# Hybrid encoder block on eight cores: gate and up weights waited for apart, w_out in quarters, first sigmoids ahead of the last attention copies, final norm one tile behind

## The chip, the cores and the metric

The kernel is one program that runs on all 8 cores of one Trainium2 chip. Each core computes one of the 8 sequences of the batch and does not talk to the others; all of them read the same kind of weights from HBM at about the same time. The metric is the device time in microseconds (us) of the slowest core. The engines are named as in the profile: PE (TensorE, matrix products; PEld is its weight load), DVE (VectorE), ACT (ScalarE), POOL (GpSimd), SP (SyncE). Nearly all weights are loaded by DMAs that POOL issues.

## The reference, cut to what matters

```python
x = x + 0.5 * swiglu(rmsnorm(x, ffn1_norm), ...)       # (silu(h @ w_gate) * (h @ w_up)) @ w_down
h = rmsnorm(x, mix_norm)
proj = h @ w_in
y_na = neighbourhood_attention(...) @ w_br_na
y_diff = rmsnorm(differential_attention(...)) * (1 - lam_init) @ w_br_diff
y_mem = memory_attention(...) @ w_br_mem
g = sigmoid(h @ w_gate + b_gate)                         # three gates of 1024 channels
x = x + (g[0] * y_na + g[1] * y_diff + g[2] * y_mem) @ w_out
x = x + 0.5 * swiglu(rmsnorm(x, ffn2_norm), ...)
return rmsnorm(x, final_norm)
```

One sequence has 2048 tokens of 1024 channels, the feed-forward width is 2816, weights arrive in float32 and are cast to bfloat16 by the DMA.

## The kernel before, in words

The order of the work on each engine is written out by hand, one function for each engine and stage, and semaphores tie the engines together. `x` stays on the chip (`xs`, 16 tiles of 128 tokens), and so does its transposed normed copy `hT`. The stages, in order of time on PE, are: first feed-forward (`pe_ffn`, s=1), keys and values of the memory, memory attention, merge 0, neighbourhood attention (`pe_na`), merge 1, differential attention (`pe_df`), merge 2, output projection (`pe_out`), second feed-forward (s=2).

**Feed-forward.** The 22 columns of 128 channels come in 11 pairs, in four groups. POOL loads for each pair a gate slice and an up slice (`pool_ffn_pair`, 512 KB each as the profile counts them) into one of three slots. A unit of PE work is one column and 512 tokens: 8 matmuls of the gate (L392), then 8 of the up (L401); ACT applies silu (L433), DVE multiplies (L452). In the first group of s=1 the first two pairs feed units 0 to 3, and pair 2 feeds unit 4 and 5; between the units PE also transposes the next tokens' normed tiles (L315), which ACT scales (L256) and DVE copies to `hT` (L319). The `x` of these tokens is loaded by the same queue between pair 1 and pair 2. After a group come the down products: 32 jobs of 512 columns (L420), each added to `xs` by DVE (L466), in two PSUM banks.

**Merges.** A merge works on 8 columns by 4 blocks of 512 tokens. For each of the 32 steps PE computes a gate product (`pe_gate`, 8 matmuls, L688), three steps ahead, and a branch product (`output` in `pe_merge`, 4 matmuls, L701). ACT makes the sigmoid (`act_merge`, L719), DVE multiplies and adds (L727, L730). Gate products rotate over three PSUM banks, so gate product 3 waits for sigmoid 0. The first three gate products of merges 1 and 2 stand at the end of the attention before them, ahead of the last transposes (L789, L1099), whose copy (ACT L856, DVE L1197) completes `oT`, the input of the branch products. POOL loads a column's `w_gate` (L677, 256 KB) and branch weights (L680, 128 KB) into one of two slots, as soon as the slot's former column is used up. In merge 2, POOL issues the whole of `w_out` (L1384, 2048 KB) behind column 4.

**Last attention block.** After the last exponentials DVE reduces the block (L1174 to L1187), ACT computes logarithm and exponential for its norm (L1132, L1134), DVE scales (L1191), PE transposes (L1099), DVE copies (L1197). ACT's functions need a table in place; `ACT_TABLE_LOAD` brings another one.

**Final norm.** In the last group of s=2 ACT computes for each tile t the square sum and the reciprocal root (L1230, L248, L250; for tile 15 in two halves, L1236 to L1243). DVE's `dve_final` (L1252; L1257 for the halves of tile 15) writes the scaled tile into one of four output buffers, and SP stores it. `dve_final(t - 3)` stands behind the additions of tile t, and the last three at the end of the program.

Of the kernel before, what the change touches and what calls it, by code (L numbers as in the profile page):

```python
# [30 lines left out]
    + ["n1_hb0", "table"]  # L31
    + [f"f{s}_{k}" for s in (1, 2) for k in ("w0", "w1", "w2", "wd0", "wd1", "gate", "up", "silu", "glu", "down", "x")]
    + [f"m_{k}" for k in ("ss", "ln", "rstd", "nb", "tr", "nT", "k", "mk", "vp", "mv", "one",
# [65 lines left out]
def build_nc():  # L99
# [134 lines left out]
    with contextlib.ExitStack() as es:  # L234
# [109 lines left out]
        def pool_ffn_pair(e, s, wg_d, wu_d, pi):  # L344
            sl = pi % 3
            if pi >= 3:
                e.wait_ge(sm[f"f{s}_up"], pair_done(pi - 3))
            e.dma_start(out=wgs[s][sl], in_=kpn(wg_d[:, pi * 256:(pi + 1) * 256])).then_inc(sm[f"f{s}_w{sl}"], 16)
            e.dma_start(out=wus[s][sl], in_=kpn(wu_d[:, pi * 256:(pi + 1) * 256])).then_inc(sm[f"f{s}_w{sl}"], 16)

# [24 lines left out]
        def pe_ffn(e, s):  # L375
            for gi, grp in enumerate(GROUPS):
                ncg, c0, u0 = 2 * len(grp), 2 * grp[0], units_before(gi)
                for i, (cl, n) in enumerate(ffn_units(gi)):
# [4 lines left out]
                    if n == 0 and cc == 0:  # L383
                        e.wait_ge(sm[f"f{s}_w{sl}"], 32 * (pi // 3 + 1))
                    if u == 0 and s == 2:
# [9 lines left out]
                    if s == 1 and gi == 0 and n < 3 and cl == 5:  # L395
                        pe_norm_tile(e, 1, 4 * n + 6)
                        pe_norm_tile(e, 1, 4 * n + 7)
                    if u >= 2:
                        e.wait_ge(sm[f"f{s}_glu"], u - 1)
# [43 lines left out]
        def dve_ffn(e, s):  # L443
            for gi in range(4):
# [15 lines left out]
                for t in range(NT):  # L460
# [7 lines left out]
                    if s == 1 and gi == 3 and t >= 4:  # L468
                        dve_norm_tile(e, 2, t - 4, 8)
                    if s == 2 and gi == 3 and t >= 3:  # L470
                        dve_final(e, t - 3)

# [221 lines left out]
        def pe_merge(e, b, branch_ready):  # L694
# [12 lines left out]
            for i in range(32):  # L707
                if i + 3 < 32:
                    pe_gate(e, b, i + 3)
                if i == 0:  # L710
                    branch_ready()
                output(i)

        def act_merge(e, b):
            for i in range(32):
                bcol = 32 + GIDX[b] * 8 + i // 4
                if i >= 4:
                    e.wait_ge(sm["g_y"], 32 * b + i - 3)
                e.activation(out=sigs[b][i % 4], in_=bk(3 + i % 3), func=AF.Sigmoid, bias=par[:, bcol:bcol + 1]  # L719
                             )._wait_ge(sm["g_gp"], 32 * b + i + 1).then_inc(sm["g_sig"], 1)  # L720
# [128 lines left out]
        def act_na(e):  # L849
# [10 lines left out]
            for i in range(64):  # L860
# [8 lines left out]
                if i < 48 and i % 16 >= 8:  # L869
                    c = i % 16 - 8  # L870
                    bias(i // 16 + 1, 672 * c, 672 * c + 672)
            e.wait_ge(sm["a_s"], 65)
            turned(15, bk(2)[:, 0:256])
# [135 lines left out]
        def pe_df(e):  # L1009
# [110 lines left out]
            for U in range(256):  # L1120
# [4 lines left out]
                jobs(U)  # L1125
            for i in range(3):
                pe_gate(e, 2, i)
            job_t(16)

        def act_df(e):  # L1130
# [6 lines left out]
            for U in range(256):  # L1137
# [4 lines left out]
                if blk and kt == 6:  # L1142
                    block_end(blk)
            block_end(16)

# [113 lines left out]


        def pe_out(e):
            e.wait_ge(sm["wout"], 16)
            for i in range(32):
# [42 lines left out]
        def act(e):  # L1306
# [7 lines left out]
            act_mem(e)  # L1314
            act_merge(e, 0)
            act_na(e)
            act_merge(e, 1)
            act_df(e)
            act_merge(e, 2)
            for t in range(NT):  # L1320
# [4 lines left out]
        def dve(e):  # L1325
# [13 lines left out]
            dve_ffn(e, 2)  # L1339
            for t in range(13, 16):  # L1340
                dve_final(e, t)

        def pool(e):
# [36 lines left out]
            for c in range(2, KD):  # L1380
                pool_merge(e, 2, c)
                if c == 4:
                    e.wait_ge(sm["d_job"], JOB["T", 16] + 1)
                    e.dma_start(out=wout, in_=kpn(wout_d[:, :])).then_inc(sm["wout"], 16)  # L1384
            pool_ffn(e, 2, w2g, w2u, w2d)
# [65 lines left out]
```

## Time and profile before

| | us |
|---|---|
| median of the runs | 1848.05 (1847.68 to 1848.41) |
| profiled execution, its own time | 1850.33 |
| span of its slowest core (core 4) | 1848.8 |
| spans of the eight cores | 1842.6 to 1848.8 |
| PE busy in that span | 1770.8 (96%) |

The profile is that of core 4. All rows are in us from the start of its span unless a column is marked ns. A row of the timeline gives start, duration, engine, line and operation, count, and in brackets the idle time before it with what ended that. The sum of the prediction is made in the profiled execution; its own time is 2.3 us above the median.

### The profile page before, as it was taken

The page shows a single profiled execution, that of the slowest core. Times are in us where ns is not written, and L with a number is a line of the kernel's source. Part 1 is how long each engine was busy: PE and PEld are TensorE (multiplying, and loading weights), DVE is VectorE, ACT ScalarE, POOL GpSimd, SP SyncE. Part 2 cuts the span into 40 slices and gives each one's busy share as a digit, 9 for nine tenths or more (in the row PEclk, how much of TensorE's full clock was granted, in tenths as well). Part 3 has the DMA queues.
Part 4 walks back from the last instruction along what each step waited for, and adds up shares of the span by engine and source line. Part 5 has one row for each costly group of instructions (what it writes and reads, how often), then busy time and mean ns, then how long its engine had stood idle before and what let it go on. Part 6 is the DMA issues. An engine that isn't in the chain of part 4 may idle for free.

```text
span 1848.8 us, 29273 instructions; the slowest of 8 cores (1842.6 to 1848.8 us)
## 1 busy us (share of the span) xinstructions
PE 1770.8 (96%) x11890; PEld 936.1 (51%) x12096; DVE 814.7 (44%) x1401; ACT 728.0 (39%) x1052; POOL 139.2 (8%) x164
## 2 busy tenths in 40 slices
PE   5999999999999999989999999998999999999997
PEld 2444444444554457653567777653454444444443
DVE  2333342422743268864454445444552333424228
ACT  4520111021743347742577777852361101110125
POOL 2010000000010101301100000001100100000000
PEclk9999999999999999999999999999999999999999
DMA  9461424413172625715110100115610603133004
GB/s 216 97 78 14 43 38 46 57 24 28 20 65 24 56 27 55 68 14 52 13 18 2 19 2 2 18 15 74 77 32 15 89 3 48 33 46 57 1 1 183
DMA packets 149058, 81.88 MB, mean 44 GB/s; under 512 B 90240, under 2 KB 137632, under 8 KB 148928
## 3 DMA queue, kind: packets, MB, share of 16 engines
q0 software_dynamic: 145344, 67.71, 30.7%
q1 hardware_dynamic: 3584, 12.29, 1.9%
q8 instruction: 100, 1.64, 0.4%
q14 instruction: 30, 0.25, 0.0%
HBM read 133.00 MB, written 8.39 MB: 76 GB/s over the span
## 4 chain that ended last, share of the span: by engine, by line
PE 88%; DMA 4%; ACT 3%; DVE 2%; issue 2%; POOL 1%; DVEq 0%; SPq 0%; ACTq 0%; POOLq 0%
PE P L420 17%; PE B L392 16%; PE P L688 8%; PE P L401 8%; PE B L401 8%; PE B L1061 6%; PE B L701 4%; PE P L1043 4%; PE B L774 2%; PE B L780 2%; DMA R<-ffn_w_up 2%; DMA R<-w_gate 2%; PE B L573 1%; PE B L1274 1%; PE P L1274 1%
## 5 line engine op out<-in xcount | busy, mean ns | idle before, releaser
L433 ACT ACTIVATE R<-B 128x512 f32<-128x512 f32 x176 | 105.0, 597 | 699.0 <-PE B L392 698.9
L392 PE MATMUL B<-hT,R 128*128 128x512 bf16 x1378 | 333.2, 382 | 12.7 <-DMA R<-ffn_w_up 10.2
L420 PE MATMUL P<-R 128*128 128x512 bf16 x1380 | 310.5, 379 | 3.0 <-issue 0.7
L1139 ACT ACTIVATE R<-P 128x1024 bf16<-128x1024 f32 x256 | 254.9, 1023 | 59.6 <-PE P L1043 38.7
L392 PEld LDWEIGHTS B<-hT,R 128*128 128x128 bf16 x1408 | 137.6, 98 | 177.9 <-issue 16.3
L466 DVE SCALAR_TENSOR_TENSOR xs<-P,xs 128x512 f32<-128x512 f32 x256 | 176.8, 691 | 112.9 <-PE P L420 112.2
L420 PEld LDWEIGHTS P<-R 128*128 128x128 bf16 x1408 | 132.2, 97 | 175.4 <-issue 28.9
L688 PE MATMUL P<-hT,R 128*128 128x512 bf16 x753 | 184.3, 388 | 15.3 <-DMA R<-w_gate 10.9
L452 DVE TENSOR_TENSOR R<-B,R 128x512 bf16<-128x512 f32 x88 | 60.8, 691 | 252.8 <-PE B L401 245.4
L401 PE MATMUL B<-hT,R 128*128 128x512 bf16 x688 | 167.1, 383 | 0.8
L452 DVE TENSOR_TENSOR R<-P,R 128x512 bf16<-128x512 f32 x88 | 60.8, 691 | 238.4 <-PE P L401 222.5
L401 PE MATMUL P<-hT,R 128*128 128x512 bf16 x689 | 164.7, 379 | 0.8
L1061 PE MATMUL B<-R 128*128 128x129 bf16 x2048 | 162.8, 220 | 1.9
L1061 PEld LDWEIGHTS B<-R 128*128 128x128 bf16 x2048 | 133.2, 98 | 57.9 <-DVE R L1174 12.0
L719 ACT ACTIVATE R<-P,par 128x512 f32<-128x512 f32 x96 | 65.5, 687 | 185.7 <-PE P L688 185.7
L727 DVE TENSOR_TENSOR R<-B,R 128x512 f32<-128x512 f32 (+1 forms) x96 | 66.3, 691 | 151.3 <-PE B L701 151.3
L688 PEld LDWEIGHTS P<-hT,R 128*128 128x128 bf16 x768 | 75.8, 99 | 107.7 <-issue 17.6
L401 PEld LDWEIGHTS B<-hT,R 128*128 128x128 bf16 x704 | 69.5, 99 | 85.2 <-issue 3.8
L401 PEld LDWEIGHTS P<-hT,R 128*128 128x128 bf16 x704 | 68.7, 98 | 82.4
L1043 PE MATMUL P<-R 128*128 128x512 bf16 x353 | 107.4, 379 | 2.5 <-ACT R L1139 0.8
L865 ACT ACTIVATE R<-P 128x640 bf16<-128x640 f32 (+1 forms) x128 | 79.7, 676 | 52.8 <-PE P L806 39.6
L701 PE MATMUL B<-R 128*128 128x512 bf16 x375 | 97.6, 384 | 0.5
(168 smaller groups left out, 1703.9 us busy)
## 6 DMA issues: line engine op xcount, KB each, us to landing
R<-ffn_w_gate POOLq DMA_DIRECT2D x22, 512.0 KB, 9.2
R<-ffn_w_up POOLq DMA_DIRECT2D x22, 512.0 KB, 11.5
R<-ffn_w_down POOLq DMA_DIRECT2D x6, 1536.0 KB, 19.3
y<-R SPq DMA_DIRECT2D x15, 512.0 KB, 2.6
R<-w_in POOLq DMA_DIRECT2D x28, 256.0 KB, 6.1
xs<-x POOLq DMA_DIRECT2D x3, 2048.0 KB, 34.9
R<-w_gate POOLq DMA_DIRECT2D x24, 256.0 KB, 5.2
R<-nab POOLq DMA_DIRECT2D x4, 1344.0 KB, 16.5
```

The source lines that it names most:

```text
L392: ins = e.matmul(pg, lhsT=wgs[s][sl][:, k, cc * 128:(cc + 1) * 128], rhs=hT[:, k, n * 512:(n + 1) * 512], start=(k == 0), stop=(k == KD - 1))
L401: ins = e.matmul(pu, lhsT=wus[s][sl][:, k, cc * 128:(cc + 1) * 128], rhs=hT[:, k, n * 512:(n + 1) * 512], start=(k == 0), stop=(k == KD - 1))
L420: ins = e.matmul(bk(4 + d % 2), lhsT=actT[:, c, t * 128:(t + 1) * 128], rhs=wds[gi % 2][:, c, j * 512:(j + 1) * 512], start=(c == 0), stop ...
L433: e.activation(out=sgs[u % 2], in_=bk(u % 2), func=AF.Silu)._wait_ge(sm[f"f{s}_gate"], u + 1).then_inc(sm[f"f{s}_silu"], 1)
L452: e.tensor_tensor(out=actT[:, cl, n * 512:(n + 1) * 512], in0=bk(2 + u % 2), in1=sgs[u % 2], op=ALU.mult)._wait_ge(sm[f"f{s}_up"], u + 1). ...
L466: e.scalar_tensor_tensor(out=xt, in0=bk(4 + d % 2), scalar=0.5, in1=xt, op0=ALU.mult, op1=ALU.add)._wait_ge(sm[f"f{s}_down"], d + 1).then_ ...
L688: ins = e.matmul(bk(3 + i % 3), lhsT=wgts[b][c % 2][:, k, :], rhs=hT[:, k, n * 512:(n + 1) * 512], start=(k == 0), stop=(k == KD - 1))
L701: ins = e.matmul(bk(i % 3), lhsT=wbrs[b][c % 2][:, k, :], rhs=oT[:, k, n * 512:(n + 1) * 512], start=(k == 0), stop=(k == 3))
L865: e.activation(out=nE[i % 2][hh][:, 0:128 * w], in_=pairs[hh][:, 0:128 * w], func=AF.Exp).then_inc(sm["a_exp"], 1)
L1043: ins = e.matmul(ps, lhsT=kk, rhs=ql if kt // 4 < n else qr, start=True, stop=True)
L1061: ins = e.matmul(banks[a // 3][:, (a % 3) * 129:(a % 3) * 129 + 129], lhsT=dE[U % 3][:, m * 512 + j * 128:m * 512 + j * 128 + 128], rhs=dv ...
L1139: e.activation(out=dE[U % 3], in_=pairs[U % 2][:, :], func=AF.Exp, bias=-SLOPES[blk // 4] * 512.0 * abs(kt // 4 - blk % 4))._wait_ge(sm["d ...
```

## The change

Four independent edits. (1) The semaphore of a feed-forward slot is split: the gate slice and the up slice have one each, and PE waits for the gate slice before the gate product and for the up slice only before the up product. (2) `w_out` is loaded by four DMAs of two of its eight row blocks each, behind columns 4, 5, 6 and 7 of merge 2; `pe_out` waits for all four. (3) In merge 1, ACT makes sigmoids 0 to 2 ahead of the copy of the last transposes. In merge 2, gate product 3 stands ahead of the last transposes, and sigmoid 0 ahead of the last block's logarithm and exponential. (4) `dve_final(t - 1)` stands behind the additions of tile t, and only tile 15 remains at the end.

```diff
@@ pool_ffn_pair
-            e.dma_start(out=wgs[s][sl], ...).then_inc(sm[f"f{s}_w{sl}"], 16)
-            e.dma_start(out=wus[s][sl], ...).then_inc(sm[f"f{s}_w{sl}"], 16)
+            e.dma_start(out=wgs[s][sl], ...).then_inc(sm[f"f{s}_wg{sl}"], 16)
+            e.dma_start(out=wus[s][sl], ...).then_inc(sm[f"f{s}_wu{sl}"], 16)
@@ pe_ffn
                     if n == 0 and cc == 0:
-                        e.wait_ge(sm[f"f{s}_w{sl}"], 32 * (pi // 3 + 1))
+                        e.wait_ge(sm[f"f{s}_wg{sl}"], 16 * (pi // 3 + 1))
...
+                    if n == 0 and cc == 0:
+                        e.wait_ge(sm[f"f{s}_wu{sl}"], 16 * (pi // 3 + 1))
                     if u >= 2:
                         e.wait_ge(sm[f"f{s}_glu"], u - 1)
@@ dve_ffn
-                    if s == 2 and gi == 3 and t >= 3:
-                        dve_final(e, t - 3)
+                    if s == 2 and gi == 3 and t >= 1:
+                        dve_final(e, t - 1)
@@ pe_merge
-                if i + 3 < 32:
+                if i + 3 < 32 and (i or b < 2):
                     pe_gate(e, b, i + 3)
@@ act_na
+            act_merge(e, 1, 0, 3)
             e.wait_ge(sm["a_s"], 65)
             turned(15, bk(2)[:, 0:256])
@@ pe_df
-            for i in range(3):
+            for i in range(4):
                 pe_gate(e, 2, i)
             job_t(16)
@@ act_df
+            act_merge(e, 2, 0, 1)
             block_end(16)
@@ new function
+        def load_wout(e, quarter):
+
+            if quarter == 0:
+                e.wait_ge(sm["d_job"], JOB["T", 16] + 1)
+            k = slice(2 * quarter, 2 * quarter + 2)
+            e.dma_start(out=wout[:, k, :], in_=kpn(wout_d[:, :])[:, k, :]).then_inc(sm["wout"], 16)
@@ pe_out
-            e.wait_ge(sm["wout"], 16)
+            e.wait_ge(sm["wout"], 64)
@@ act
-            act_merge(e, 1)
+            act_merge(e, 1, 3, 32)
             act_df(e)
-            act_merge(e, 2)
+            act_merge(e, 2, 1, 32)
@@ dve
-            for t in range(13, 16):
-                dve_final(e, t)
+            dve_final(e, 15)
@@ pool
                 pool_merge(e, 2, c)
-                if c == 4:
-                    e.wait_ge(sm["d_job"], JOB["T", 16] + 1)
-                    e.dma_start(out=wout, in_=kpn(wout_d[:, :])).then_inc(sm["wout"], 16)
+                if c >= 4:
+                    load_wout(e, c - 4)
```

On PE, at the end of the differential attention and the start of merge 2, these rows stood before; L688 is a gate product, L1099 the last transposes, L701 a branch product.

```order
L1061 MATMUL B<-R 128x129 x8
L688 MATMUL P<-hT,R 128x512 x24
L1099 MATMUL B<-identb,R 128x128 x4
L688 MATMUL P<-hT,R 128x512 x8
L701 MATMUL B<-R 128x512 x4
```

Now, with every line number two or three higher, the fourth gate product stands ahead of the transposes:

```order
L1064 MATMUL B<-R 128x129 x8
L690 MATMUL P<-hT,R 128x512 x32
L1102 MATMUL B<-identb,R 128x128 x4
L703 MATMUL B<-R 128x512 x4
L690 MATMUL P<-hT,R 128x512 x8
```

The branch product 0 thus follows the transposes directly.

On ACT, at the same place before: the last nine exponentials of scores, logarithm and exponential of the last block, the 32 sigmoids of merge 2, and the first squares of the norm behind it.

```order
L1139 ACTIVATE R<-P 128x1024 x9
L1132 ACTIVATE stat<-stat,epsb 128x4
L1134 ACTIVATE stat<-stat 128x4
L719 ACTIVATE R<-P,par 128x512 x32
L243 ACTIVATE R,stat<-xs 128x1024 x2
```

And now:

```order
L1142 ACTIVATE R<-P 128x1024 x9
L721 ACTIVATE R<-P,par 128x512
L1135 ACTIVATE stat<-stat,epsb 128x4
L1137 ACTIVATE stat<-stat 128x4
L721 ACTIVATE R<-P,par 128x512 x31
```

One sigmoid went in front, so that ACT changes between the functions twice more.

On POOL, from column 4 of merge 2 to the first load of the second feed-forward, before:

```order
L677 DMA R<-w_gate 128x8x128
L680 DMA R<-w_br_diff 128x4x128
L1384 DMA R<-w_out 128x8x1024
L677 DMA R<-w_gate 128x8x128
L680 DMA R<-w_br_diff 128x4x128
L677 DMA R<-w_gate 128x8x128
L680 DMA R<-w_br_diff 128x4x128
```

And now:

```order
L679 DMA R<-w_gate 128x8x128
L682 DMA R<-w_br_diff 128x4x128
L1270 DMA R<-w_out 128x2x1024
L679 DMA R<-w_gate 128x8x128
L682 DMA R<-w_br_diff 128x4x128
L1270 DMA R<-w_out 128x2x1024
L679 DMA R<-w_gate 128x8x128
L682 DMA R<-w_br_diff 128x4x128
L1270 DMA R<-w_out 128x2x1024
```

Each of the columns 5, 6 and 7 has now one quarter in front of it, and the fourth quarter stands in front of the feed-forward's first pair.

## Rows read from the trace of the kernel before

**Rows 1.** The page's chain of work that ended last, shares by engine

```profile
PE 88%; DMA 4%; ACT 3%; DVE 2%; issue 2%; POOL 1%; DVEq 0%; SPq 0%; ACTq 0%; POOLq 0%
```

**Rows 2.** Who waited for whom: total us, times, longest

```profile
PE P L688 <- DMA R<-w_gate: 10.9, 2, 6.5
```

**Rows 3.** Windows, first 60 us: busy us of PE, PEld, DVE, ACT, POOL; granted clock

```profile
0.00:60.00 60.00, 36.95 (x180) 17.67 (x184) 17.37 (x20) 25.23 (x42) 9.78 (x15) 0.91 1.06 218
```

**Rows 4.** DMA issues of pair 2, first feed-forward: last column us to landing

```profile
R<-ffn_w_gate POOLq DMA_DIRECT2D x1, 512.0 KB, 25.7
R<-ffn_w_up POOLq DMA_DIRECT2D x1, 512.0 KB, 30.1
```

**Rows 5.** Timeline of the first feed-forward's start

```profile
11.78 0.89 POOL L348 DMA_DIRECT2D R<-ffn_w_gate  x1
12.65 1.10 POOL L349 DMA_DIRECT2D R<-ffn_w_up  x1
...
43.02 1.44 PE L392 MATMUL B<-hT,R 128*128 128x512 bf16 x3 [6.95 <-DMA R<-ffn_w_up]
...
46.38 3.03 PE L401 MATMUL B<-hT,R 128*128 128x512 bf16 x8
...
55.12 1.89 PE L392 MATMUL B<-hT,R 128*128 128x512 bf16 x8
```

**Rows 6.** Timeline from the last neighbourhood attention to merge 1

```profile
807.96 5.34 PE L688 MATMUL P<-hT,R 128*128 128x512 bf16 x24
...
813.14 0.39 PE L789 MATMUL B<-identb,R 128*128 128x128 bf16 x4
...
816.50 3.01 PE L688 MATMUL P<-hT,R 128*128 128x512 bf16 x7 [2.98 <-ACT R L719]
...
820.56 1.89 PE L688 MATMUL P<-hT,R 128*128 128x512 bf16 x8
```

**Rows 7.** Timeline from the last differential block to merge 2

```profile
1221.56 5.13 PE L688 MATMUL P<-hT,R 128*128 128x512 bf16 x23
...
1226.66 0.30 ACT L1132 ACTIVATE stat<-stat,epsb 128x4 f32<-128x4 f32 x1 [5.91 <-DVE stat L1187]
...
1227.21 1.28 ACT L719 ACT_TABLE_LOAD   x1
...
1228.17 0.38 PE L1099 MATMUL B<-identb,R 128*128 128x128 bf16 x4 [1.49 <-DVE R L1191]
...
1228.60 0.48 DVE L1197 TENSOR_SCALAR R<-B,stat 128x512 bf16<-128x512 bf16 x1 [0.68 <-PE B L1099]
1229.25 3.20 PE L688 MATMUL P<-hT,R 128*128 128x512 bf16 x8 [0.69 <-ACT R L719]
...
1233.54 1.89 PE L688 MATMUL P<-hT,R 128*128 128x512 bf16 x8
```

**Rows 8.** DMA issues in merge 2, columns 4 and 5: us to landing

```profile
R<-w_gate POOLq DMA_DIRECT2D x1, 256.0 KB, 4.4
...
R<-w_gate POOLq DMA_DIRECT2D x1, 256.0 KB, 16.9
```

**Rows 9.** Timeline of merge 2 around column 5

```profile
1264.68 0.87 POOL L677 DMA_DIRECT2D R<-w_gate  x1 [0.31 <-issue]
...
1281.67 3.17 PE L688 MATMUL P<-hT,R 128*128 128x512 bf16 x8 [6.54 <-DMA R<-w_gate]
```

**Rows 10.** Timeline of the final norm: its first tile, and the end

```profile
1802.09 0.69 DVE L466 SCALAR_TENSOR_TENSOR xs<-P,xs 128x512 f32<-128x512 f32 x1 [0.60 <-PE P L420]
...
1803.07 0.20 ACT L250 ACTIVATE stat<-stat 128x1 f32<-128x1 f32 x1
...
1840.38 3.66 DVE L1252 SCALAR_TENSOR_TENSOR R<-xs,stat,R 128x1024 f32<-128x1024 f32 x3
...
1841.69 0.20 ACT L1243 ACTIVATE stat<-stat 128x1 f32<-128x1 f32 x1
...
1843.97 1.41 DVE L1257 SCALAR_TENSOR_TENSOR R<-xs,stat,R 128x512 f32<-128x512 f32 x2
```

More of the change, by code:

```diff
@@ L31 @@
     + ["n1_hb0", "table"]
-    + [f"f{s}_{k}" for s in (1, 2) for k in ("w0", "w1", "w2", "wd0", "wd1", "gate", "up", "silu", "glu", "down", "x")]
+    + [f"f{s}_{k}" for s in (1, 2) for k in ("wg0", "wg1", "wg2", "wu0", "wu1", "wu2", "wd0", "wd1", "gate", "up", "silu", "glu", "down", "x")]
     + [f"m_{k}" for k in ("ss", "ln", "rstd", "nb", "tr", "nT", "k", "mk", "vp", "mv", "one",
@@ L347, in pool_ffn_pair @@
                 e.wait_ge(sm[f"f{s}_up"], pair_done(pi - 3))
-            e.dma_start(out=wgs[s][sl], in_=kpn(wg_d[:, pi * 256:(pi + 1) * 256])).then_inc(sm[f"f{s}_w{sl}"], 16)
-            e.dma_start(out=wus[s][sl], in_=kpn(wu_d[:, pi * 256:(pi + 1) * 256])).then_inc(sm[f"f{s}_w{sl}"], 16)
+            e.dma_start(out=wgs[s][sl], in_=kpn(wg_d[:, pi * 256:(pi + 1) * 256])).then_inc(sm[f"f{s}_wg{sl}"], 16)
+            e.dma_start(out=wus[s][sl], in_=kpn(wu_d[:, pi * 256:(pi + 1) * 256])).then_inc(sm[f"f{s}_wu{sl}"], 16)
         def pool_ffn_down(e, s, wd_d, gi):
@@ L712, in pe_merge, with act_merge @@
                 output(i)
-        def act_merge(e, b):
-            for i in range(32):
+        def act_merge(e, b, first, last):
+            for i in range(first, last):
                 bcol = 32 + GIDX[b] * 8 + i // 4
@@ L1314, in act @@
             act_mem(e)
-            act_merge(e, 0)
+            act_merge(e, 0, 0, 32)
             act_na(e)
-            act_merge(e, 1)
+            act_merge(e, 1, 3, 32)
             act_df(e)
-            act_merge(e, 2)
+            act_merge(e, 2, 1, 32)
             for t in range(NT):
```

## The prediction, made before the changed kernel ran

> **What bounds the kernel now.** I read the chain of work that ended last first: PE has 88% of it, DMA 4%, ACT 3%, DVE 2% [rows 1]. PE is the bound, and almost nothing can be won inside its products, so the question is how long PE stands still, and at which of its two clock levels it works after a standstill. The list of waits shows the first: two waits for `w_gate` take 10.9 us [rows 2]. The windows show the second: over the first 60 us PE was granted 0.91 of its clock [rows 3], so part of that stretch ran at 1.2 instead of 2.4 GHz. One gate product of 8 matmuls shows both levels: 24 matmuls from 807.96 to 813.14 are 0.216 us each, 1.73 for 8 [rows 6]; after a wait of 6.95 us the 8 took 46.38 - 43.02 = 3.36 us [rows 5]. Then I read the timeline at the five places that the diff touches. All times below are those of the profiled execution (1850.33 us, span 1848.8); it stands 2.3 above the median of 1848.05, and I take the sum off the median unchanged.
>
> **Part 1, gate and up apart.** Pair 0 may start some 2 us earlier, but that is worth nothing: behind it PE waits anyway for pair 2, until 43.02, after 6.95 us of idling [rows 5]. That wait decides. The gate slice of pair 2 lands at 11.78 + 25.7 = 37.5, the up slice at 12.65 + 30.1 = 42.8 [rows 4, 5]. Now unit 4's gate product runs inside the gap, whatever its clock (3.4 us at most, done by 40.9), and the up product starts where the gate product stood, at 43.0. At the low level it ends some 3.4 us later, the transposes behind it start at about 46.4 instead of 46.38 + 3.03 - 0.16 = 49.25: 2.9 us earlier. From there to unit 6 at 55.12 [rows 5] ACT, PE and DVE hand over in turn; a part of gate product 5 may now run at the low level, and I take off 0.2: **2.7 us**. Ends: if the low spell after 43.0 is as long as before, only 8 matmuls at the high level are won, 1.7; if PE keeps its high level through the broken gap, 49.25 - (43.02 + 1.73) = 4.5. In the second feed-forward the slices are loaded tens of us ahead of use, and nothing changes; nor does a queue, since no DMA moves.
>
> **Part 2, sigmoids of merge 1 in front.** Before, PE was through with three gate products and the transposes (813.14 on), then waited 2.98 us for sigmoid 0, and its next 7 matmuls took 3.01 at the low level [rows 6]. Now ACT can make sigmoid 0 as soon as gate product 0 is done (807.96 + 1.73 = 809.7): the table load of 1.28 us [rows 7] fits before that. A sigmoid is under 0.76 (1228.49 to 1229.25, rows 7), the three follow the gate products and end by about 814.1, the copy by 814.8. PE goes from the transposes straight to gate product 3, 813.36 to 815.09, then to branch product 0, which waits for the copy in vain, then to gate product 4 at 815.95. It stood at 820.56 [rows 6]: **4.6 us**. Cover: the copy is hidden under gate product 3; without that it would cost about 0.6. Low end 3.0, the idle alone.
>
> **Part 3, merge 2.** Four gate products now run from 1221.56 to 1228.48 [rows 7]. Sigmoid 0 is done by 1224.3, and the added table load (1.28) by 1225.6, ahead of the logarithm at 1226.66 that waits for DVE [rows 7]; so DVE's scaling is not later. A second added load is the one that stood there before. The transposes wait for gate product 3: 1228.48 instead of 1228.17. DVE's copy came 0.43 after them and took 0.48 [rows 7], so `oT` is complete at 1229.4, branch product 0 runs to 1230.3, and gate product 4 starts there (sigmoid 1 is ready at 1229.2). It stood at 1233.54: **3.2 us**. About half is the wait, half the low level in which gate product 3 took 3.20 instead of 1.73. If PE falls to the low level in the remaining gap of some 0.7 us, 1.5 stay; the high end is 3.5. The Trainium skill (ScalarE: Activation LUTs, What ACT_TABLE_LOAD costs) puts a switch of tables at 2.66 us, 1.28 of load and 1.38 of draining. By that the logarithm here would be 0.3 late and sigmoid 1 another 1.4, which would shift gate product 4 by some 0.7 and make the sum 0.7 smaller. The trace speaks against it: the load starts 0.02 behind the exponential and lasts 1.28.
>
> **Part 4, w_out in quarters.** The gate slice of column 5 was issued at 1264.68, behind 2048 KB of `w_out`, and took 16.9 us; that of column 4 took 4.4 [rows 8, 9]. So the 2048 KB cost it 12.5, a quarter costs about 3.1, and the slice lands after 7.5, at 1272.2. PE wants it at 1281.67 - 6.54 = 1275.1 [rows 9]: 2.9 us of slack, no wait. The wait of 6.54 goes, and so does the low level after it (3.17 shown for 8 matmuls against 1.89, rows 6, 9; about 1.4): **7.9 us**. Columns 6 and 7 get a quarter in front too. Each has the same 10.4 us between issue and use, so each has the 2.9 of slack. POOL's issue of a quarter (about 0.9) falls into the time in which it waits for PE. What is late next: the fourth quarter, issued when five gate products (1.73) and eight branch products (0.86) still stand ahead of `pe_out`, 15 us, and needing 3.1 besides a load's own 4.4 at most; and the feed-forward's first pairs, later by 3, which are wanted only behind the whole output projection. Both are covered. Low end 5.5, if 2.4 us of wait come back over the three columns; the high end is the 7.9 itself, as nothing more than this wait can go.
>
> **Part 5, the final norm.** At the end DVE had three whole tiles to scale from 1840.38, 1.22 each, and began tile 15's halves at 1843.97 [rows 10]. Now one whole tile stands there, until 1841.6; the root of tile 15 is ready at 1841.89, and the halves start at about 1841.95: 2.0 us. At the other end of the group there is a cost. The root of tile 0 is ready at 1803.27, the additions of tile 1 are done at 1802.78 [rows 10]. DVE now waits 0.5 there, scales until 1804.5 and adds until 1805.2, and PE, which wants that bank two jobs of 1.30 us behind 1802.09, at 1804.7, stands for 0.5. From then on DVE's work for one tile (two additions of 0.69 and 1.22) is 2.60 against PE's 12 matmuls of 0.216, 2.59: even. Net **1.4 us**, ends 1.0 and 2.0.
>
> The sum is 2.7 + 4.6 + 3.2 + 7.9 + 1.4 = 19.8 us: 1850.3 - 19.8 = 1830.5 for an execution like the profiled one, 1848.05 - 19.8 = 1828.2 for the median. The low ends sum to 12.7 (1835.3), the high ends to 4.5 + 4.6 + 3.5 + 7.9 + 2.0 = 22.5 (1825.5).
>
> **The rivals.** (A) *Each quarter costs a stall of its own; slower.* The price of a DMA in front may lie in the transfer's own start and end and not in its bytes. Then columns 5, 6 and 7 each wait. The point from which it decides is 10.4 - 4.4 = 6.0 us for one quarter. If a quarter delays as much as the whole did, 12.5, each column loses 7.9, 23.7 in all where 7.9 were lost before: 1848.05 - 11.9 + 15.8 = 1852. Against it: the slice behind `w_out` landed at 1281.6, and what it alone needs is 4.4, so it was moving while `w_out` still was. The Trainium skill (DMA: Bandwidth & Descriptors, the table of the two cost components) gives every DMA a fixed 2.0 us besides its bytes; added to the 3.1, a quarter would cost 5.1, the slice would land at 1274.2, and 0.9 of slack would be left, which makes this rival and the next less far off. (B) *A part of the wait returns.* Eight cores load at the same moments; if each of the three columns waits 2 us and takes the low level after it, 6 us are lost again: 1834. (C) *The final norm runs at ACT's pace.* With one tile between, ACT has 2.6 us for square, logarithm and exponential of a tile. If that were 0.6 longer than DVE's turn, 15 tiles would cost 9: 1837. For: tile 0 shows exactly such a wait. Against: that one has a table load of 1.28 in it. (D) *The edits move sigmoids and loads, but the standstills stay*, since PE waits for something else there, as merge 2 for DVE's reduction; parts 2 and 3 would then give 3 instead of 7.8: 1833.
>
> **How the numbers follow.** Forecast 0.70; A 0.03; B 0.12; C 0.05; D 0.10. The predicted time is the forecast's, 1828. The low ends and B and D reach to 1835, and executions of one kernel differed by some 2.5 us; the range is 1822 to 1837. It leaves out A, half of C and little below. A difference of 2%, 37 us, is about what a measurement of this kernel can tell from no change. No case comes near it on either side: 0.01 faster by over 2%, 0.98 within, 0.01 slower.
>
> **What the new profile would show.** Part 1: unit 4's gate product at 37.5 to 41, its up product at 43, unit 6 near 52.4. Part 2: no idle ahead of gate product 3, gate product 4 eight us after the first one started. Part 3: a table load on either side of the logarithm, gate product 4 at 8.7 us after gate product 0. Part 4: no wait of PE for `w_gate` in merge 2, and gate slices that land 7 to 9 us after issue. Part 5: a wait of DVE of 0.5 for tile 0's root and none later, and 2 us less between the last product and the end. The forecast is wrong if `w_gate` stays in the waits of merge 2, or if DVE waits for ACT at every tile of the final norm.

## The result, and the profile after

| | before | after |
|---|---|---|
| median of the timed runs | 1851.51 us (8 runs) | 1830.38 us (9 runs) |
| profiled execution | 1850.33 | 1829.61 |
| span of its slowest core (core 4 in both) | 1848.8 | 1828.1 |
| spans of the eight cores | 1842.6 to 1848.8 | 1821.4 to 1828.1 |
| mean granted clock of the cores | 0.990 to 0.994 | 0.996 to 0.999 |

The ratio is 0.9896 (95% interval 0.9883 to 0.9908), which is 19.2 us of 1848.05 (17.0 to 21.6). In some executions of either kernel one die was granted a lower clock and took longer; the medians of this table include these, and every ratio, and every median further on, leaves them out. The forecast was 19.8 less, 1828, and the range 1822 to 1837 holds the time. By 2% the two kernels count as the same.

I cut the span of core 4 in both traces at the same instructions:

| stretch on PE, core 4 | before | after | difference | forecast |
|---|---|---|---|---|
| start to the gate product of unit 6 | 55.12 | 51.95 | -3.2 | -2.7 |
| unit 6 to gate product 0 of merge 1 | 752.8 | 752.5 | -0.3 | 0 |
| gate product 0 to gate product 4, merge 1 | 12.60 | 7.99 | -4.6 | -4.6 |
| from there to gate product 0 of merge 2 | 401.0 | 401.3 | +0.3 | 0 |
| gate product 0 to gate product 4, merge 2 | 11.98 | 8.71 | -3.3 | -3.2 |
| from there to the first product of `pe_out` | 83.08 | 75.11 | -8.0 | -7.9 |
| first product of `pe_out` to the end | 532.2 | 530.5 | -1.7 | -1.4 |

The differences sum to 20.7, the difference of the spans. Now the lines that answer to those of before, all of core 4.

The page's chain of work that ended last [rows 1]: PE has 90% instead of 88, DMA 2% instead of 4.

```profile
PE 90%; ACT 3%; DMA 2%; DVE 2%; issue 2%; POOL 0%; DVEq 0%; ACTq 0%; SPq 0%; POOLq 0%
```

The waits of PE for weights (total us, times, longest) [rows 2]. One wait for `w_gate` is left of two, and it is not the one of merge 2.

```profile
PE P L690 <- DMA R<-w_gate: 5.7, 1, 5.7
PE B L392 <- DMA R<-ffn_w_gate: 4.9, 1, 4.9
PE B L403 <- DMA R<-ffn_w_up: 0.7, 1, 0.7
```

The timeline of the first feed-forward's start (start, duration, engine, line) [rows 5]. Unit 4's gate product runs in what was the gap, at the low level (1.44 for 3 and 1.88 for 4 matmuls). Its up product starts at 44.21 and runs at the high level; the transposes of L315 come at 45.93, where they came at 49.25.

```profile
39.95 1.44 PE L392 MATMUL B<-hT,R 128*128 128x512 bf16 x3 [4.91 <-DMA R<-ffn_w_gate]
...
41.61 1.88 PE L392 MATMUL B<-hT,R 128*128 128x512 bf16 x4 [0.22 <-issue]
...
44.21 1.89 PE L403 MATMUL B<-hT,R 128*128 128x512 bf16 x8 [0.72 <-DMA R<-ffn_w_up]
...
45.93 0.61 PE L315 MATMUL P<-identb,R 128*128 128x128 bf16 x8
...
51.95 1.24 PE L392 MATMUL B<-hT,R 128*128 128x512 bf16 x5
```

Merge 1 [rows 6]. The sigmoids (L721) follow the gate products, the copy (L858) comes after the third of them, and no bracket ahead of PE's gate product 3 at 810.07 speaks of a wait.

```profile
804.45 5.34 PE L690 MATMUL P<-hT,R 128*128 128x512 bf16 x24
...
806.37 0.69 ACT L721 ACTIVATE R<-P,par 128x512 f32<-128x512 f32 x1 [1.82 <-PE P L690]
...
810.07 1.67 PE L690 MATMUL P<-hT,R 128*128 128x512 bf16 x7
810.41 0.59 ACT L858 ACTIVATE R<-B 128x512 bf16<-128x512 bf16 x1
...
812.44 0.81 PE L690 MATMUL P<-hT,R 128*128 128x512 bf16 x3
```

Merge 2 [rows 7]. Four gate products in one piece, then the transposes at 1220.48. There is a table load before the logarithm (1216.20, finished 1.4 us before DVE delivers) and one behind the exponential. PE's idle time left is 0.78, for DVE's copy.

```profile
1213.79 6.85 PE L690 MATMUL P<-hT,R 128*128 128x512 bf16 x31
...
1215.50 0.69 ACT L721 ACTIVATE R<-P,par 128x512 f32<-128x512 f32 x1 [1.22 <-PE P L690]
1216.20 1.28 ACT L1135 ACT_TABLE_LOAD   x1
...
1218.89 0.30 ACT L1135 ACTIVATE stat<-stat,epsb 128x4 f32<-128x4 f32 x1 [1.40 <-DVE stat L1191]
1219.21 0.21 ACT L1137 ACTIVATE stat<-stat 128x4 f32<-128x4 f32 x1
1219.44 1.28 ACT L721 ACT_TABLE_LOAD   x1
...
1220.48 0.39 PE L1102 MATMUL B<-identb,R 128*128 128x128 bf16 x4
1220.73 1.84 ACT L721 ACTIVATE R<-P,par 128x512 f32<-128x512 f32 x3
...
1221.64 1.02 PE L703 MATMUL B<-R 128*128 128x512 bf16 x4 [0.78 <-DVE R L1201]
...
1222.50 1.67 PE L690 MATMUL P<-hT,R 128*128 128x512 bf16 x7
```

The DMA issues of `w_gate` in merge 2, columns 4 to 7 (last column: us to landing) [rows 8]. The first has nothing in front, the other three a quarter of `w_out`: 7.2 to 7.8, where the slice behind the whole took 16.9. Over all eight cores the three columns took 6.0 to 8.2.

```profile
R<-w_gate POOLq DMA_DIRECT2D x1, 256.0 KB, 4.4
R<-w_gate POOLq DMA_DIRECT2D x1, 256.0 KB, 7.8
R<-w_gate POOLq DMA_DIRECT2D x1, 256.0 KB, 7.7
R<-w_gate POOLq DMA_DIRECT2D x1, 256.0 KB, 7.2
```

The final norm [rows 10]: the group's first tiles, then the end.

```profile
1782.44 1.28 ACT L248 ACT_TABLE_LOAD   x1
...
1784.30 1.28 DVE L1256 SCALAR_TENSOR_TENSOR R<-xs,stat,R 128x1024 f32<-128x1024 f32 x1 [0.53 <-ACT stat L250]
...
1786.33 1.89 PE L422 MATMUL P<-R 128*128 128x512 bf16 x8 [0.70 <-DVE xs L468]
...
1821.63 0.69 DVE L468 SCALAR_TENSOR_TENSOR xs<-P,xs 128x512 f32<-128x512 f32 x1 [0.34 <-PE P L422]
...
1822.23 1.27 DVE L1256 SCALAR_TENSOR_TENSOR R<-xs,stat,R 128x1024 f32<-128x1024 f32 x1
...
1823.78 1.41 DVE L1261 SCALAR_TENSOR_TENSOR R<-xs,stat,R 128x512 f32<-128x512 f32 x2 [0.27 <-ACT stat L1247]
```

And the group of that scaling with its waits: 15 tiles, 0.5 us of waiting for ACT in all.

```profile
L1256 DVE SCALAR_TENSOR_TENSOR R<-xs,stat,R 128x1024 f32<-128x1024 f32 x15 | 19.1, 1275 | 0.5 <-ACT stat L250 0.5
```

### The profile page after: what moved, and what is told of

Same layout as the page of the kernel before. It is cut to its first block, busy times and chain, and to the rows that moved or that the text cites. A ratio compares the mean times of both kernels' runs of the same rounds, so it can differ in the third digit from the quotient of the medians.

```text
span 1828.1 us, 29300 instructions; the slowest of 8 cores (1821.4 to 1828.1 us)
## 1 busy us (share of the span) xinstructions
PE 1763.1 (96%) x11890; PEld 934.1 (51%) x12096; DVE 814.6 (45%) x1401; ACT 730.6 (40%) x1054; POOL 141.1 (8%) x167
## 4 chain that ended last, share of the span: by engine, by line
PE 90%; ACT 3%; DMA 2%; DVE 2%; issue 2%; POOL 0%; DVEq 0%; ACTq 0%; SPq 0%; POOLq 0%
PE P L422 16%; PE B L392 15%; PE P L690 9%; PE P L403 8%; PE B L403 8%; PE B L1064 6%; PE B L703 4%; PE P L1046 4%; PE B L776 3%; PE B L782 2%; DMA xs<-x 2%; PE B L575 2%; PE B L1285 2%; PE P L1285 1%; PE B L1014 1%
## 5 line engine op out<-in xcount | busy, mean ns | idle before, releaser
L690 PE MATMUL P<-hT,R 128*128 128x512 bf16 x753 | 179.9, 381 | 6.5 <-DMA R<-w_gate 5.7
L403 PE MATMUL P<-hT,R 128*128 128x512 bf16 x689 | 164.7, 379 | 0.8
L721 ACT ACTIVATE R<-P,par 128x512 f32<-128x512 f32 x96 | 65.7, 687 | 178.9 <-PE P L690 178.9
L690 PEld LDWEIGHTS P<-hT,R 128*128 128x128 bf16 x768 | 75.1, 98 | 96.4 <-issue 7.8
## 6 DMA issues: line engine op xcount, KB each, us to landing
R<-ffn_w_up POOLq DMA_DIRECT2D x22, 512.0 KB, 11.8
```

What stands on the lines that cost most here:

```text
L403: ins = e.matmul(pu, lhsT=wus[s][sl][:, k, cc * 128:(cc + 1) * 128], rhs=hT[:, k, n * 512:(n + 1) * 512], start=(k == 0), stop=(k == KD - 1))
L690: ins = e.matmul(bk(3 + i % 3), lhsT=wgts[b][c % 2][:, k, :], rhs=hT[:, k, n * 512:(n + 1) * 512], start=(k == 0), stop=(k == KD - 1))
```

## The experiments

Each kernel is the kernel before or the changed one with the edit shown. Where stages are given for all cores, they are cut like those of the table above. The kernel before ran beside them too: its median was 1850.12 beside the four parts alone (16 runs) and 1848.95 and 1848.94 beside the rest (5 runs each). The parts have the numbers of the prediction; parts 2 and 3, the sigmoids of the two merges, are one edit, which its expectation calls part 3.

### Each part alone

**Part 1 alone**, on the kernel before (that is the semaphore's part of the diff and nothing else).

```diff
-                        e.wait_ge(sm[f"f{s}_w{sl}"], 32 * (pi // 3 + 1))
+                        e.wait_ge(sm[f"f{s}_wg{sl}"], 16 * (pi // 3 + 1))
...
+                    if n == 0 and cc == 0:
+                        e.wait_ge(sm[f"f{s}_wu{sl}"], 16 * (pi // 3 + 1))
```

> The kernel before with part 1 alone: gate and up slices have a semaphore each. My theory: PE does unit 4's gate product inside its wait for pair 2, and this is the whole effect, so the gate product of unit 6, at 55.1 us before, starts 2.7 to 3.2 earlier (near 52), and the time falls by about 3 us (1851.5 to 1848.5, ratio 0.998). Rival (clock): what counts is not the product moved but that TensorE no longer works at the low level after one long wait; then the up product of unit 4 runs at the high level (8 matmuls in 1.9 us as shown, not 3.0), and the gain is 4 or more wherever that is so. Rival (nothing): the transposes and ACT's norm set unit 6, which then stays at 55.

Measured: 1847.68, ratio 0.9987 (0.9974 to 1.0), so the time alone does not tell it from no change. On the eight cores unit 6 starts at 50.5 to 54.0, mean 51.7; before at 53.3 to 57.5, mean 54.7. So the stage gains 3.0 on the average, and the cores differ by more than that, with the moment at which the slices land. Unit 4's up product took 1.89 on five cores and 2.47 to 2.52 on three, on none the 3.0 that it took before: the clock of the expectation's first rival is there, though its gain of 4 is not.

**Part 4 alone**, the quarters.

```diff
-                if c == 4:
-                    e.wait_ge(sm["d_job"], JOB["T", 16] + 1)
-                    e.dma_start(out=wout, in_=kpn(wout_d[:, :])).then_inc(sm["wout"], 16)
+                if c >= 4:
+                    load_wout(e, c - 4)
```

> The kernel before with part 4 alone: w_out in quarters behind columns 4 to 7 of merge 2. My theory (bytes in front): w_gate of columns 5, 6 and 7 lands 7 to 8 us after its issue, PE has no wait for w_gate in merge 2, and the time falls by 7.9 us (ratio 0.9957). Rival (each DMA has a price of its own): landings of 9.5 or more and a wait at one or more columns, gain under 6.

Measured: 1840.28, ratio 0.9956 (0.9937 to 0.9975), 8.1 us. From gate product 4 of merge 2 to `pe_out` the eight cores take 75.1 to 75.2, where they took 83.1 to 85.2. What core 4 still waits for is merge 1's wait:

```profile
PE P L688 <- DMA R<-w_gate: 3.3, 1, 3.3
```

**Parts 2 and 3 alone**, the sigmoids and gate product 3.

```diff
-            for i in range(3):
+            for i in range(4):
                 pe_gate(e, 2, i)
...
+            act_merge(e, 1, 0, 3)
             e.wait_ge(sm["a_s"], 65)
...
+            act_merge(e, 2, 0, 1)
             block_end(16)
```

> The kernel before with part 3 alone: first sigmoids in front of the last copies in merges 1 and 2, gate product 3 of merge 2 in front of the last transposes. My theory: from gate product 0 to gate product 4 it takes 8.0 us in merge 1 (12.6 before) and 8.7 in merge 2 (12.0 before), and both gains reach the end: 7.8 us less (ratio 0.9958). Rival (given back): merge 1's column 5 waits for w_gate behind three loads of w_in, and merge 2's for w_gate behind w_out; if these landings are set by the clock of the queue and not by PE's progress, the waits grow by what PE comes earlier, and the gain is 1 to 4 us.

Measured: 1843.29, ratio 0.9974 (0.9961 to 0.9987), 4.8 us (2.4 to 7.2): less than the 7.8 expected. The profiled execution, 1842.91, is 7.4 under the profiled one of before. In it the two stages are what was forecast on every core: 7.99 to 8.00 in merge 1 and 8.71 to 8.93 in merge 2 (the 0.22 between them is one matmul without a record). What they replace is not the same on every core. In the profile of before, cores 5 and 7 took 10.92 in merge 1 where the others took 12.5 to 12.6, and core 6 took 10.50 in merge 2 where the others took 11.84 to 12.20. So a core gains from 1.8 to 3.5 in merge 2 and 2.9 or 4.5 to 4.6 in merge 1, by the clock level that it happened to have behind the wait; the mean of the eight is 7.2. That accounts for 0.6 of the missing 3.0 and not for the rest. The gain was not given back, as the rival has it: in the mean of the eight cores the stretch from merge 1 to merge 2 took 396.9 (398.1 before), and that from gate product 4 of merge 2 to `pe_out` 84.2 in both. And over all these runs the mean span of the eight cores fell by 7.0 (1844.8 to 1837.8), the median of the times by 6.8. So the part is worth about 7, and the ratio's 4.8 is low within its interval; no run shows why. Merge 2's wait stays, 5.9 on core 4 as the longest of two:

```profile
PE P L688 <- DMA R<-w_gate: 9.4, 2, 5.9
```

**Part 5 alone**, the final norm.

```diff
-                    if s == 2 and gi == 3 and t >= 3:
-                        dve_final(e, t - 3)
+                    if s == 2 and gi == 3 and t >= 1:
+                        dve_final(e, t - 1)
```

> The kernel before with part 5 alone: final norm one tile behind instead of three. My theory: 2.0 us less between the last addition and tile 15's halves, 0.5 to 0.9 us more at the start of the last down group, where DVE waits for tile 0's root: net 1.1 to 1.7 us less (ratio 0.9992). Rival (ACT's pace): DVE waits for a root at every tile, and the time rises by up to 9 us.

Measured: 1848.3, ratio 0.999 (0.9977 to 1.0002), 1.8 us, by the time alone not to be told from no change. From `pe_out` to the end the cores take 530.2 to 531.0, where they took 532.0 to 532.2. DVE waits for ACT's root once for a whole tile, 0.5 us, as in the whole change. The four ratios together make 0.93% or 17.2 us, the whole change 1.04% or 19.2; within their intervals the parts add up.

### What in w_out made the wait: bytes or the DMA itself

```diff
-                if c >= 4:
-                    load_wout(e, c - 4)
+                if c == 4:
+                    for quarter in range(4):
+                        load_wout(e, quarter)
```

> The changed kernel, with the four quarter loads of w_out issued one behind the other behind column 4, so that column 5's w_gate has all four in front. It tells bytes from a price of each DMA. My theory (bytes in front, 3.1 us for 512 KB): w_gate of column 5 lands 17 us after its issue or a little more, PE waits 6.5 to 8 for it, and merge 2 from gate product 4 to the output projection takes 83 to 86 us, as before the change; columns 6 and 7 don't wait. Rival (each DMA also has 2 us of its own, one behind the other): landing at 22 or more, a wait of 12, 89 us or more.

Measured: 1841.52 in the profiled execution. From gate product 4 to `pe_out` the cores take 83.7 to 85.3, and the wait of merge 2 is back once, 6.2 to 7.5 (core 0 below, total of both merges, times, longest). It is what the single DMA of 2048 KB cost, 6.5 to 7.4. Column 5's slice landed 15.0 to 16.2 after its issue, where it took 16.9 to 17.7 behind the single DMA, but POOL's three further issues also put its own issue later; from the first issue of `w_out` to the landing of the slice it is 18.4 in the mean of the eight cores in both kernels. So four DMAs cost no more than one of their size: rival A's premise, a price of its own for each transfer, does not hold here, and what delays the slice is bytes in front of it.

```profile
PE P L690 <- DMA R<-w_gate: 11.5, 2, 7.5
```

```diff
-                if c >= 4:
-                    load_wout(e, c - 4)
+                if c in (4, 6):
+                    load_wout(e, c - 4)
+                    load_wout(e, c - 3)
```

> The changed kernel, with two quarters behind column 4 and two behind column 6. My theory: 1024 KB in front cost 6.3 us, and the slice of column 5 lands 10.7 to 11.3 us after its issue, against 10.4 of slack: PE waits 0.3 to 1 at columns 5 and 7, and merge 2 from gate product 4 to the output projection takes 75.5 to 78 us (75.1 with one quarter each). Rival (each DMA has 2 us of its own): landings of 15, waits of 4 to 5 and low clock behind them at both columns, 86 us.

Measured: 1829.69 in the profiled execution. The slices of columns 5 and 7, with two quarters in front, landed after 8.5 to 11.8, against the forecast's 10.4 of slack: the cores take 75.1 to 78.3 where all took 75.1 with quarters, three do not wait, and the others wait at one or both columns, up to 1.7 at one and 2.9 in all. One execution's time does not show it; the stage does.

### The clock behind the wait for pair 2

Part 1 gave more than forecast from the landing on. Was that the clock? The first kernel makes PE wait for both slices again, at pair 2 only.

```diff
+                    if s == 1 and n == 0 and cc == 0 and pi == 2:
+                        e.wait_ge(sm[f"f{s}_wu{sl}"], 16)
```

> The changed kernel, but for pair 2 of the first feed-forward PE waits for gate and up slice before the gate product, as before the change. It is the control of the next run. From the start of the first product behind that wait to unit 6's gate product: 12.1 us, as in the profile before (43.0 to 55.1), with the products behind the wait at the low level (8 matmuls in 3.4 us).

The second has the same wait, but puts 8 more matmuls ahead of it, on the slice that has landed and into a bank that nobody reads. Nothing of the computation is left out in either kernel.

```diff
+                    if s == 1 and n == 0 and cc == 0 and pi == 2:
+                        for k in range(KD):
+                            e.matmul(bk(4), lhsT=wgs[s][sl][:, k, 0:128], rhs=hT[:, k, 0:512], ...)
+                        e.wait_ge(sm[f"f{s}_wu{sl}"], 16)
```

> As the run before it, with 8 extra matmuls of the landed gate slice into a bank that nobody reads, in the place where the change has unit 4's gate product; the real gate product still comes behind the wait for the up slice. It moves no work ahead, and only keeps TensorE at work inside the wait. If the 4.4 us that part 1 won between the landing and unit 6 are 1.7 of product moved and 2.7 of clock (theory after the result), this run has the high level behind the wait, and needs 9.4 to 10 us from there to unit 6. If only the moved product counts (the prediction's account, low level kept behind the wait), it needs 12 as the control.

Measured: 1831.96 and 1830.53 in the profiled executions, which says little; the stage says more. From the first product behind the wait to unit 6's gate product, the cores of the first take 10.67 to 11.90, all with that product at 3.2 to 3.6. In the second seven cores take 9.32 to 10.31, and the product is at 1.89 to 1.92 on six of them and at 2.87 on the seventh; core 7 has it at 3.57 and takes 11.63. Core 3 of the first:

```profile
42.96 3.57 PE L394 MATMUL B<-hT,R 128*128 128x512 bf16 x8 [7.97 <-DMA R<-ffn_w_up]
46.32 2.62 PE L405 MATMUL B<-hT,R 128*128 128x512 bf16 x8
48.78 0.61 PE L315 MATMUL P<-identb,R 128*128 128x128 bf16 x8
...
54.66 1.67 PE L394 MATMUL B<-hT,R 128*128 128x512 bf16 x7
```

Core 3 of the second, with the added products at L387 (the useful gate product is L396 here):

```profile
40.71 3.19 PE L387 MATMUL P<-hT,R 128*128 128x512 bf16 x8 [5.23 <-DMA R<-ffn_w_gate]
44.54 1.89 PE L396 MATMUL B<-hT,R 128*128 128x512 bf16 x8 [0.64 <-DMA R<-ffn_w_up]
46.26 1.89 PE L407 MATMUL B<-hT,R 128*128 128x512 bf16 x8
47.99 0.61 PE L315 MATMUL P<-identb,R 128*128 128x128 bf16 x8
...
53.87 1.46 PE L396 MATMUL B<-hT,R 128*128 128x512 bf16 x6
```

From the product behind the wait to the transposes it is 5.82 against 3.45. The 2.4 us between them are clock alone, since both have the same two products there. The changed kernel has one product less behind the landing, 7.74 on core 4 against 9.33 on core 3 here: that is the other 1.6. The added work does not settle the level for certain: on core 7 it ran mostly at the high level itself (2.38 for its 8), PE then stood 1.17, and the product behind that was at the low level.

### Versions on top of the change

**A logarithm ahead of the final norm.** The load of 1.28 at 1782.44 stands between tile 0's square sum and its root. One logarithm of a constant, in front of the stage, brings the table earlier.

```diff
         def act_final(e):
+            e.activation(out=stat[:, 42:43], in_=epsb[:, 0:1], func=AF.Ln).then_inc(sm["table"], 1)
```

> The changed kernel, with one small logarithm ahead of the final norm's first square, so that ACT's table is in place while it waits for tile 0. My theory: tile 0's root comes 1.3 us earlier, DVE no longer waits for it at tile 1, and from the output projection's start to the end it takes 529.6 us instead of 530.4: 0.5 to 0.9 us less, under what the timing can tell (ratio to before 0.989). Rival: the 0.9 us lost at the group's start came from DVE's load (two more tiles), not from tile 0's root; then nothing changes.

Measured: 1828.58, ratio to before 0.989 (0.9873 to 0.9908). By the time that is the changed kernel's own. By the trace the last stage takes 529.6 to 529.8 on all eight cores, where the changed kernel takes 530.2 to 530.5, and DVE's first scaling has no wait in front any more (core 4):

```profile
1782.03 1.06 ACT L1235 ACTIVATE R<-xs 128x1024 bf16<-128x1024 f32 x1 [2.99 <-DVE xs L468]
...
1783.21 0.30 ACT L248 ACTIVATE stat<-stat,epsb 128x1 f32<-128x1 f32 x1
...
1784.44 1.28 DVE L1257 SCALAR_TENSOR_TENSOR R<-xs,stat,R 128x1024 f32<-128x1024 f32 x1
```

**w_in spread over three columns.** The one wait for `w_gate` that the change leaves is in merge 1. There POOL issues a small load, `corr` (128 KB), and three slices of `w_in` (256 KB each) behind column 4, and then the gate slice of column 5, which takes 14.0 to land. Changed kernel, core 4, timeline and then that slice's issue:

```profile
842.49 0.55 POOL L1380 DMA_DIRECT2D R<-corr  x1
843.02 2.65 POOL L986 DMA_DIRECT2D R<-w_in  x3
845.63 0.92 POOL L679 DMA_DIRECT2D R<-w_gate  x1
...
859.73 3.25 PE L690 MATMUL P<-hT,R 128*128 128x512 bf16 x8 [5.68 <-DMA R<-w_gate]
```

```profile
R<-w_gate POOLq DMA_DIRECT2D x1, 256.0 KB, 14.0
```

Each core waits there for a time of its own, 1.6 to 5.7, and core 4, the slowest, waits longest. The edit does to the three loads of `w_in` what the change did to `w_out`: one behind each of columns 5, 6 and 7. `corr` stays where it is.

```diff
-                    load_df_w(e, 1)
+                if c >= 5:
+                    load_df_part(e, 1, c - 5)
```

> The changed kernel, with the three w_in loads of differential head 1, all issued behind column 4 of merge 1 in both kernels, spread: one behind column 5, 6 and 7 each, as w_out now is in merge 2. My theory: the wait for w_gate of column 5 in merge 1 (0 to 5.7 us, different on every core and in every execution, and a low clock behind it where it is long) goes; the stretch from gate product 4 of merge 1 to gate product 0 of merge 2 is 393.9 us on every core (395.9 to 401.3 in the profile after); the slowest core's time falls by 5 to 7 us, ratio to before 0.986. Rival: 256 KB in 512-byte pieces cost more than the 6 us of slack and columns 6 and 7 wait in turn, or head 1's weights come late for the first block of the differential attention: no gain.

Measured: 1824.79 (1823.7 to 1825.16), ratio to before 0.9868 (0.9851 to 0.9886). No core waits for `w_gate` at all; from gate product 4 of merge 1 to merge 2 all take 393.9 to 394.2, where the changed kernel takes 395.9 to 401.3. The spans are 1820.0 to 1823.3. This is 5.1 us under the changed kernel's median (1829.84), about the longest wait. It beats both kernels, the one before by 24 us. On core 4 the waits for weights that are left are in the first feed-forward, this one and 0.7 for `ffn_w_up`:

```profile
PE B L392 <- DMA R<-ffn_w_gate: 4.4, 1, 4.4
```

**Both together.**

> The changed kernel with w_in_spread and table_ahead together, the candidate for a better version. Both act on separate stages: 393.9 us from merge 1 to merge 2 on every core and 529.6 to 529.8 from the output projection's start to the end. Expected 1824.0 us, 0.7 less than w_in_spread alone (1824.8) and 6 less than the changed kernel, ratio to before 0.986. If the stages weren't separate, one of the two numbers would be missing in its trace.

Measured: median 1824.68 of six runs, five of them 1823.69 to 1825.81 and one 1848.62, in which cores 6 and 7 alone were over 1823; it makes the ratio 0.989 with a wide interval, 0.983 to 0.995. The trace has both gains on all eight cores, 393.9 to 394.2 and 529.6 to 529.7. By time the table's 0.7 cannot be told from nothing.

## Why the prediction was right or wrong, step by step

**What bounds the kernel** was read right: nothing inside PE's products changed, and all that was won is idle time and the low level behind it. The mean granted clock rose from 0.990 to 0.997 on core 4.

**Part 1, 2.7 forecast, 3.2 measured.** The mis-sized step is the clock behind the wait: the text had unit 4's up product at 43.0 "at the low level", ending some 3.4 later, and the transposes 2.9 earlier. On core 4 it ran at the high level, 1.72 to the transposes where the two products of before took 6.23: 4.5 earlier, counted from the landing. That is the case which the text kept as its upper end, PE keeping the high level through the broken gap. Of this 1.3 was lost again: the slice landed 1.2 us later in this execution (44.21 instead of 43.02), and the hand-overs behind it took 6.02 instead of 5.87. That 3.2 is so near 2.7 is luck: two deviations that nearly cancel. The pair with and without added matmuls shows the cause: the same wait, the same work behind it, 2.4 us apart by what PE did in the gap. It is not certain on a given core: in the profile of after, cores 0, 6 and 7 had the up product at 3.57 and core 3 at 3.02, which is the case that the forecast took; the other four had it at 1.89 to 2.03. On cores 0, 6 and 7 the gate product had run partly at the high level (2.40 to 2.77 for 8) and PE then stood 1.1 to 1.8. Core 0:

```profile
42.96 3.57 PE L403 MATMUL B<-hT,R 128*128 128x512 bf16 x8 [1.76 <-DMA R<-ffn_w_up]
```

**Part 2, 4.6 and 4.6.** Gate product 4 started 8.0 after gate product 0, the idle time ahead of gate product 3 is gone, and the copy (0.59) was hidden under gate product 3. But 4.6 is what core 4 gained. A core that had kept the high level through its wait, as cores 5 and 7 had, had only 2.9 to win; on the mean core the two merges together give 7.2 and not 7.9.

**Part 3, 3.2 and 3.3.** The links of the chain were there: table load finished before the logarithm, sigmoid 1 in time, 0.78 of idle time for DVE's copy, no low level in it. The Trainium skill (ScalarE: Activation LUTs, What ACT_TABLE_LOAD costs) would have had gate product 4 some 0.7 later, by 1.38 of draining at each switch. The trace does not show that here: the load at 1216.20 starts 0.01 behind the sigmoid, the one at 1219.44 starts 0.02 behind the exponential, and the sigmoid at 1220.73 follows 0.01 behind the load. Gate product 4 came 8.71 after gate product 0, as forecast without the draining.

**Part 4, 7.9 and 8.0.** The slice was forecast to land 7.5 after issue, and took 7.2 to 7.8 on core 4. The estimate that a queue's delay goes with the bytes ahead, a quarter of 12.5, holds, and four quarters in a row bring the whole delay back. That decides against rival A, and also against B, since none of the three columns waits on any core. The Trainium skill (DMA: Bandwidth & Descriptors, the table of the two cost components) has a fixed 2.0 us for every DMA. Added to the forecast's 3.1 and 4.4 that is an estimate of 9.5, and no slice on any core took over 8.2; behind one another in a queue, the fixed part is not paid in a row here.

**Part 5, 1.4 and 1.7.** The end gained 2.0 as forecast: from the last addition to tile 15's halves 4.19 became 2.15. The start cost 0.9 instead of 0.5: PE stood 0.70 for its bank (1786.33), not 0.5. From the halves to the end 0.5 less was spent than before, 4.32 instead of 4.83, while the last stores went out. All eight cores show this, and six of eight with part 5 alone; it was not in the text, and what makes it was not tried. Rival C is out: DVE waits once, 0.5, and ACT follows within its turn.

**What the text did not see** is the wait of merge 1. It counted that column's `w_gate` wait only in the total of 10.9. It changes from core to core and from execution to execution (0 to 4.35 before, 1.6 to 5.7 after). On core 4 it grew by 1.3, of which 1.0 came back because the products behind it were sooner at the high level; the stretch grew by 0.3. In both profiles the core with the longest such wait is the slowest. Without it the changed kernel is some 5 us faster, as much as parts 1 and 5 brought together. Rival D did not come true: neither standstill stayed.

## What to carry to other kernels

A slice that is wanted soon waits in its queue for the bytes ahead of it, so a large load that is wanted late goes in pieces between the small ones, each smaller than the slack of the slice behind it; look for every place with that pattern, not for the one with the longest wait in one execution. Price a removed wait with the clock level of the work behind it, and give it both values, since that level differs between cores that do the same. Where one core sets the time, compare the same stage over all cores before and after: an edit whose stage became equal on all of them has done its work, and one whose stage still scatters has left a wait.

## What the runs showed of the hardware that was not expected

The clock level behind a wait of some 3 us is not settled by the program. In the kernel before, six of eight cores of one execution stood 2.75 ahead of gate product 3 of merge 1. Cores 2 and 4 show 2.98 and 7 matmuls [rows 6], which is the same wait with the record of the first matmul (0.22) missing, so the prediction's 2.98 is 2.75. Core 3 then took 2.90 for its 8, core 5 only 1.90:

```profile
814.91 2.90 PE L688 MATMUL P<-hT,R 128*128 128x512 bf16 x8 [2.75 <-ACT R L719]
815.84 1.90 PE L688 MATMUL P<-hT,R 128*128 128x512 bf16 x8 [2.75 <-ACT R L719]
```

For merge 2 core 6 shows the same: behind the same 0.69 of idle time ahead of gate product 3 it took 1.90 where core 4 took 3.20 [rows 7].

```profile
1225.09 1.90 PE L688 MATMUL P<-hT,R 128*128 128x512 bf16 x8 [0.69 <-ACT R L719]
```

Matmuls whose result nobody needs, put into a wait, kept the product behind it at the high level on six of eight cores; without them it took 3.2 to 3.6 on all eight.

The bytes in front do not settle the landing of one slice on one core. In merge 1 the gate slice of column 5 has three times 256 KB of `w_in` and 128 KB of `corr` in front; by bytes it would take some 4.4 + 12.5 x 896 / 2048 = 9.9, an estimate from the landings of rows 8. It took 14.0 on core 4 and 9.9 to 12.3 on the other seven, and in the kernel before 7.4 to 12.6. The estimate is near the low end after the change and in the middle before it; where the spread comes from was not tried. With the slices moved apart, no core waited.
